# Attention: scores of two packs of the same branch and query block in one step, none in the next

## The chip, the cores and the metric

One of the NeuronCores of a Trainium2 chip runs the whole program; nothing is shared with another core. The metric is the time of one execution in microseconds on the device.

## The reference

The program is a trunk of four residual layers over 512 tokens of width 1024: sparse attention, a gated MLP over chunks, causal pooling, sparse attention again, each followed by a SwiGLU feed-forward block, and a final norm. The change touches the attention (layers 0 and 3). Its queries form 16 heads in 4 groups; each group has one head of keys and values for each of three branches:

```python
sc = einsum('bgpqd,bgnd->bgpqn', qb, k_cmp)       # compressed keys, 31 of them
p_c = softmax(where(valid_c, sc, NEG_INF))
ss = einsum('bgpqd,bgqnld->bgpqnl', qb, k_sel)    # selected blocks, causal
p_s = softmax(where(valid_s, ss, NEG_INF))
sw = einsum('bgpqd,bgkd->bgpqk', qb, kwb)         # sliding window, causal
p_w = softmax(where(valid_w, sw, NEG_INF))
o = gate0 * (p_c @ v_cmp) + gate1 * (p_s @ v_sel) + gate2 * (p_w @ v_w)
```

With 512 tokens, at most 16 blocks of 64 and a window of 512, the selected and the window branch both come to causal attention over all keys, each with its own keys and values.

## The kernel before, in words

The five engines each have an instruction list written out by hand; semaphores alone order them. Weights stream from HBM in blocks of 512 KB: SyncE loads a block, ScalarE copies it to `w_hi` (L563), VectorE subtracts to get `w_lo` (L915), so that each product of two float32 values is made of three fp32r matmuls (`mm3`). Four slots (`RING`) hold the blocks; a slot can be written when the matmuls that read it are done.

Attention works on items: 4 groups times 4 query blocks of 128 tokens, the last block (`t` = 3) first. An item is cut into packs: one pack of the compressed branch with four heads (`r` = 0), and then eight (head, branch) units, the selected branch first, in packs of 1 unit for `t` = 3 and 2, 2 units for `t` = 1, 4 units for `t` = 0. A unit of block `t` has 128 (t + 1) keys. So an item has 9, 9, 5 or 3 packs, a group 26, a layer 104.

A pack passes through a pipeline, one pack a step. In step s, PE makes the scores of pack s (`scores`, two matmuls a unit, high and low half of the keys, the query stationary), the transposes of the probabilities of pack s - 2 (`turn`, L1736), and the products with the values of pack s - 3 (`products`); after some steps it also transposes an item's finished output (`turn_out`, L1766). Scores lie in two PSUM banks by turns. VectorE takes the scores plus the mask, with the maximum of each row (`maximum`: L1222 with its reading of the accumulator; three operations L1209, L1212, L1215 for a compressed pack). ScalarE takes the exponent (L772; L767 for a compressed pack), and copies the transposed probabilities from PSUM (`copy_pack`, L759) for the products. VectorE also normalises finished sums (L1242 to L1247 for two branches, L1257 to L1262 for the third), takes the low halves of later queries (L1192) and of the output (L1271). GpSimd adds the branches. VectorE's list for step s begins with the maximum of pack s, ScalarE's with the copy of pack s - 2 and then the exponent of pack s.

Before a score is written, its bank must have been read: the scores of pack p wait for the maximum of pack p - 2:

```python
wait_past(pe, max_ready, p0 + p - 1)
```

The first four steps are laid between the matmuls of the value projection (`values`, four weight blocks): steps 0 and 1 after its second block, steps 2 and 3 after its third, and the rest follows the fourth:

```python
values(B + V, range(4, 8), {1: first_packs, 2: next_packs}, done=val_done)
rest()
```

On VectorE the maxima of packs 0 and 1 stand behind the split of the weight block three ahead and the queries' low halves of item 2; those of packs 2 and 3 behind the next split, whose slot is the one that the value projection's third block leaves, and the low halves of item 3. After them it copies the four tiles of values out of PSUM (L1176), for which the first products wait.

All matmuls but the transposes have L1479 (`mm`) as their line. In the rows, `hid_hi` and `hid_lo` are the keys of the selected and window branch, `mix_hi` and `xs_hi` beside them are queries, `kc` the compressed keys, `tmp` and `vbd_all` values, `attn` scores and probabilities, `branch` sums and output.

Of the kernel before, what the change touches and what calls it, by code (L numbers as in the profile page):

```python
# [32 lines left out]
P = 128  # L33
# [3 lines left out]
TT = S // P  # L37
# [106 lines left out]
def t_of(i):  # L144

    return TT - 1 - i % TT


def packs_of_layer():

    out = []
    for i in range(ITEMS):
        n = HEADS_PER_PACK[t_of(i)]
        out += [(i, 0, 1)] + [(i, r, n) for r in range(1, 9, n)]
    return out


PACKS = packs_of_layer()  # L160
NPACKS = len(PACKS)
# [19 lines left out]
def units(p):  # L181

    i, r, n = PACKS[p]
    if t_of(i) == 0:
        return [(br, r // 2 + j) for j in range(2) for br in range(2)]
    return [((r + k - 1) // 4, (r + k - 1) % 4) for k in range(n)]


def pack_width(p):
    i, r, n = PACKS[p]  # L190
    return P if r == 0 else n * P * (t_of(i) + 1)


def score_bank(l0, p):

    return (l0 + p % 2) % RING


def turn_bank(l0, p):

    return (l0 + 2 + p % 2) % RING
# [7 lines left out]
def build(nc, x_in, positions, stream, params, consts, b_s, out, mixers=MIXERS):  # L209
    plan = Plan(mixers)  # L210
    ctx = ExitStack()
    with ctx:
# [11 lines left out]
        def sem(name):  # L224
            return ctx.enter_context(nc.semaphore(name))
# [45 lines left out]
        bank = [ctx.enter_context(nc.psum_tensor(f"bank{i}", [P, S], F32)) for i in range(4)]  # L271
# [6 lines left out]
        q_home = [mix_hi[:, 4:8, :], mix_hi[:, 4:8, :], xs_hi[:, 0:4, :], xs_hi[:, 0:4, :]]  # L278
# [5 lines left out]
        key_hi = hid_hi[:, :, :].rearrange("p (r g) t -> p r g t", r=2)  # L284
        key_lo = hid_lo[:, :, :].rearrange("p (r g) t -> p r g t", r=2)
# [17 lines left out]
        def f32(ap):  # L303
            return ap.bitcast(F32)
# [8 lines left out]
        def col(name, i):  # L313
# [36 lines left out]
        score_ready, max_ready, cmax_ready, prob_ready = (sem(n) for n in (  # L350
            "score_ready", "max_ready", "cmax_ready", "prob_ready"))
# [18 lines left out]
        def wait_copied(eng, a, p):  # L370

            if p >= 0:
                eng.wait_ge(pt_dve if BY_DVE[p] else pt_act,
                            a * (DVE_PACKS if BY_DVE[p] else ACT_PACKS) + rank(p))
# [1102 lines left out]
        def _(pe):  # L1477
            def mm(out_, w, v, start, stop):
                return nc.tensor.matmul(out_, w, v, start=start, stop=stop)  # L1479
# [139 lines left out]
            def nsa(l, a):  # L1619
# [59 lines left out]
                def turn_gates():  # L1679
# [4 lines left out]
                    last.then_inc(gate_turned, 1)  # L1684

                steps, rest = attention(l, a)

                def first_packs():
# [12 lines left out]
            def attention(l, a):  # L1701
                p0, i0, l0 = NPACKS * a, ITEMS * a, plan.out_block(l)

                def scores(p):

                    i, first, n = PACKS[p]
                    g, t = i // TT, t_of(i)
                    dst = bank[score_bank(l0, p)]
                    wait_past(pe, max_ready, p0 + p - 1)
                    if first == 0:  # L1710
                        pe.wait_ge(q_lo_ready, 2 * (i0 + i + 1))
                        for j in range(4):
                            mm(dst[:, bass.ts(j, 2 * NCMP)], q_home[g][:, j, bass.ts(t, P)],
                               kc[:, g, :, :].rearrange("p c n -> p (c n)"), j == 0, False)
                        last = mm(dst[:, 0:2 * P].rearrange("p (j c n) -> p j c n", j=4, c=2)[:, :, 0, :], ident_b[:, :],
                                  cmask_b[:, t, :].rearrange("p (j n) -> p j n", j=4), False, True)
                    elif t == 0:
                        for j in range(2):
                            q = q_home[g][:, units(p)[2 * j][1], 0:P]
                            both = dst[:, bass.ts(j, 2 * P)].rearrange("p (b w) -> p b w", b=2)  # L1720
                            mm(both, q, key_hi[:, :, g, 0:P], True, False)
                            last = mm(both, q, key_lo[:, :, g, 0:P], False, True)
                    else:
                        w = P * (t + 1)
                        for k, (br, j) in enumerate(units(p)):
                            q = q_home[g][:, j, bass.ts(t, P)]
                            mm(dst[:, bass.ts(k, w)], q, key_hi[:, br, g, 0:w], True, False)
                            last = mm(dst[:, bass.ts(k, w)], q, key_lo[:, br, g, 0:w], False, True)
                    last.then_inc(score_ready, 1)

                def turn(p):

                    pe.wait_ge(prob_ready, p0 + p + 1)
                    wait_copied(pe, a, p - 2)
                    for k in range(pack_width(p) // P):
                        last = nc.tensor.transpose(bank[turn_bank(l0, p)][:, bass.ts(k, P)], prob[:, p % 4, bass.ts(k, P)],  # L1736
                                                   ident[:, :])
                    last.then_inc(prob_t, 1)

                def products(p):  # L1740

                    i, first, n = PACKS[p]
                    g, t = i // TT, t_of(i)
                    wait_copied(pe, a, p)
                    if first == 0:
                        if i == 0:
                            pe.wait_ge(taken, plan.mix[l] + NSA_OUT)
                            pe.wait_ge(val_ones, a + 1)
                            pe.wait_ge(vbd_ready, 16 * (a + 1))
                        wait_past(pe, cs_scaled, i0 + i)  # L1750
                        last = mm(bank[4][:, 0:4 * VW], pt[:, p % 4, 0:P], vbd[g], True, True)
                    else:
                        if first == (5 if t else 1):
                            wait_past(pe, w_scaled, i0 + i)
                        for k, (br, j) in enumerate(units(p)):
                            for kb in range(t + 1):
                                last = mm(bank[5 + br][:, bass.ts(j, VW)], pt[:, p % 4, bass.ts(k * (t + 1) + kb, P)],
                                          val[:, kb, g + GROUPS * br, :], kb == 0, kb == t)
                    last.then_inc(pv_done, 1)
# [9 lines left out]
                def steps(lo, hi):  # L1769

                    for s in range(lo, hi):
                        if s < NPACKS:
                            scores(s)
                        if 0 <= s - TURN < NPACKS:
                            turn(s - TURN)
# [16 lines left out]
                def rest():  # L1792
                    for s in range(LATE, NPACKS + SUM_T):
                        steps(s, s + 1)
                        if s == LATE:
                            products(LATE - 1 - MULT)
                        if 0 <= s - MULT < NPACKS:
                            products(s - MULT)
                        for i in items_at(s, LAST_W, SUM_T):
                            if i < ITEMS - 1:  # L1800
                                turn_out(i)
                        if NPACKS <= s + 1 < NPACKS + MULT:
                            k = s + 1 - NPACKS
                            out_part(0, 2 * k, 2 * k + 2)
                    out_part(1, 0, MT - 2)
                    turn_out(ITEMS - 1)
                    out_part(2, 0, 2)
                    pe.wait_ge(o_lo_ready, i0 + ITEMS)
                    out_part(0, MT - 2, MT)
                    out_part(1, MT - 2, MT)  # L1810
                    out_part(2, 2, MT)

                return steps, rest

            def sgu(l):
# [86 lines left out]
            n = plan.norms - 1  # L1902
            pe.wait_ge(sq_step, FIRST_SQUARES + SQUARES * (n - 1) + 2 * MT - 3)
            for t in range(TT):
                last = mm(bank[5][:, 2 * t:2 * t + 2], work[:, 0, bass.ts(t, P)], f32(ones[:, 0:2]), True, True)
# [20 lines left out]
            for t in range(TT):  # L1926
                last = mm(bank[6][:, 2 * t:2 * t + 2], work2[:, 0, bass.ts(t, P)], f32(ones[:, 0:2]), True, True)
# [129 lines left out]
```

## Time and profile before

| what | value |
|---|---|
| median of 3 runs | 2392.85 us (2390.38 to 2394.16) |
| profiled execution | 2390.76 us, span 2388.4 us |
| TensorE matmuls (PE) | 2377.3 us busy, 100% of the span |
| weight loads (PEld) | 2008.9 us, 84% |
| VectorE (DVE) | 1334.7 us, 56% |
| ScalarE (ACT) | 900.6 us, 38% |
| GpSimd (POOL) | 308.5 us, 13% |
| mean granted clock of TensorE | 0.999 of full speed |

Busy time counts an engine as busy from the start to the end of an instruction; matmuls overlap, so a busy PE says nothing about the distance between two of them. That is read from the starts. The first attention begins near 133 us and ends near 313, the second lies from 1794 to 1975.

### The profile page before, as it was taken

The numbers are of one execution on the slowest core, as the hardware profiler recorded it, in microseconds if no ns is written. First come the engines' busy times: TensorE is split into PE (matmuls) and PEld (weight loads), VectorE is DVE, ScalarE is ACT, GpSimd is POOL, SyncE is SP. The second block draws the span as 40 slices with busy tenths as digits, with TensorE's granted clock in tenths as the row PEclk, the third lists the DMA queues.
The fourth block names the chain that finished last, engine by engine and source line by source line (L and its number), as shares of the span: only waits on it lengthen the run. The fifth ranks groups of instructions, "written<-read, shape, count | busy, mean of one in ns | idle before, by whom it ended". The sixth has DMA issues, their size and how long they took to land.

```text
span 2388.4 us, 33645 instructions
## 1 busy us (share of the span) xinstructions
PE 2377.3 (100%) x11808; PEld 2008.9 (84%) x11808; DVE 1334.7 (56%) x2198; ACT 900.6 (38%) x1374; POOL 308.5 (13%) x305
## 2 busy tenths in 40 slices
PE   9999999999999999999999999999999999999998
PEld 8889988888888888888888888888889998888887
DVE  8667765444465664343587644446766675534444
ACT  6267743222233432222333322223426783322223
POOL 2211140000030120000033000003421114000003
PEclk9999999999999999999999999999999999999999
DMA  4810013232333232322233223233560002223232
GB/s 157 222 54 2 2 62 106 88 106 88 106 106 106 89 106 88 106 97 97 93 101 105 98 89 104 89 105 106 136 191 27 2 2 88 97 88 106 88 104 90
DMA packets 64472, 220.56 MB, mean 92 GB/s; under 512 B 7664, under 2 KB 7792, under 8 KB 64368
## 3 DMA queue, kind: packets, MB, share of 16 engines
q1 hardware_dynamic: 58608, 209.09, 26.4%
q0 software_dynamic: 5184, 8.40, 1.7%
q10 hardware_dynamic: 576, 1.69, 0.2%
q8 instruction: 65, 1.06, 0.2%
q14 instruction: 39, 0.32, 0.0%
HBM read 208.65 MB, written 2.10 MB: 88 GB/s over the span
## 4 chain that ended last, share of the span: by engine, by line
PE 98%; DVE 1%; DMA 0%; issue 0%; ACT 0%; DVEq 0%; SPq 0%
PE bank L1479 95%; PE bank L1736 3%; DMA raw<-stream 0%; PE bank L1766 0%; DVE branch L1247 0%; DVE attn L1209 0%; DVE branch L1262 0%; DVE big L1472 0%; DVE nmax L1212 0%; DVE attn L1215 0%; DVE rden L1242 0%; ACT L579 0%; DVE rden L1244 0%; ACT w_hi L563 0%; DVE rden L1259 0%
## 5 line engine op out<-in xcount | busy, mean ns | idle before, releaser
L1479 PE MATMUL bank<-xs_hi,w_hi 128*128 128x512 f32 x1808 | 708.4, 392 | 0.5 <-DVE work L1093 0.4
L1479 PE MATMUL bank<-xs_hi,w_lo 128*128 128x512 f32 x1808 | 703.6, 389 | 0.0
L1479 PE MATMUL bank<-xs_lo,w_hi 128*128 128x512 f32 x1808 | 703.5, 389 | 0.0
L915 DVE TENSOR_TENSOR w_lo<-raw,w_hi 128x1024 fp32r<-128x1024 f32 x372 | 473.2, 1275 | 236.8 <-ACT w_hi L563 232.5
L563 ACT ACTIVATE w_hi<-raw 128x1024 fp32r<-128x1024 f32 x373 | 391.9, 1051 | 444.8 <-PE bank L1479 239.5
L1479 PEld LDWEIGHTS bank<-xs_hi,w_hi 128*128 128x128 f32 x1808 | 339.4, 188 | 72.0 <-issue 2.2
L1479 PEld LDWEIGHTS bank<-xs_lo,w_hi 128*128 128x128 f32 x1808 | 339.4, 188 | 70.9 <-issue 1.0
L1479 PEld LDWEIGHTS bank<-xs_hi,w_lo 128*128 128x128 f32 x1808 | 339.3, 188 | 70.8
L1479 PE MATMUL bank<-hid_hi,w_hi 128*128 128x512 f32 x720 | 280.6, 390 | 0.0
L1479 PE MATMUL bank<-hid_lo,w_hi 128*128 128x512 f32 x720 | 280.1, 389 | 0.0
L1479 PE MATMUL bank<-hid_hi,w_lo 128*128 128x512 f32 x720 | 280.1, 389 | 0.0
L982 DVE TENSOR_TENSOR x<-bank,x 128x512 f32 (+1 forms) x128 | 88.4, 691 | 303.3 <-PE bank L1479 303.2
L481 POOL TENSOR_TENSOR work<-x 128x512 f32<-128x512 f32 x8 | 15.5, 1943 | 1466.4 <-DVE x L982 1382.2
L629 ACT ACTIVATE hid_hi<-tmp 128x512 f32 (+1 forms) x88 | 55.6, 632 | 388.3 <-DVE tmp L1026 388.3
L1222 DVE CUSTOM_DVE_ANT_0 attn<-bank,causal_b 128x512 f32<-128x512 f32 (+3 forms) x256 | 118.8, 488 | 86.6 <-PE bank L1479 85.9
L1479 PE MATMUL bank<-tmp,attn 128*128 128x65 f32 x1280 | 163.4, 269 | 1.3 <-DVE branch L1262 1.3
L1479 PEld LDWEIGHTS bank<-tmp,attn 128*128 128x128 f32 x1280 | 157.0, 192 | 4.0 <-issue 2.5
L1479 PEld LDWEIGHTS bank<-hid_hi,w_hi 128*128 128x128 f32 x720 | 135.1, 188 | 29.1 <-DVE hid_lo L1031 1.3
L615 ACT ACTIVATE tmp<-tmp 128x512 f32<-128x512 f32 x88 | 55.6, 632 | 273.7 <-DVE tmp L1017 273.7
L1479 PEld LDWEIGHTS bank<-hid_hi,w_lo 128*128 128x128 f32 x720 | 135.1, 188 | 28.2
L1479 PEld LDWEIGHTS bank<-hid_lo,w_hi 128*128 128x128 f32 x720 | 135.1, 188 | 28.0
L1022 DVE TENSOR_TENSOR tmp<-bank,rstat 128x512 f32<-128x512 f32 x88 | 60.8, 690 | 142.5 <-PE bank L1479 142.5
(206 smaller groups left out, 2719.6 us busy)
## 6 DMA issues: line engine op xcount, KB each, us to landing
raw<-stream SPq DMA_DIRECT2D x371, 512.0 KB, 3.2
w_f<-stream SPq DMA_DIRECT2D x18, 512.0 KB, 3.8
hid_hi<-mix_hi POOLq DMA_DIRECT2D x32, 128.0 KB, 6.6
hid_lo<-mix_hi POOLq DMA_DIRECT2D x32, 128.0 KB, 6.6
x<-x_in SPq DMA_DIRECT2D x8, 256.0 KB, 8.5
out<-big SPq DMA_DIRECT2D x8, 256.0 KB, 2.7
raw<-stream ACTq DMA_DIRECT2D x2, 512.0 KB, 7.6
big<-consts SPq DMA_DIRECT2D x1, 640.0 KB, 9.7
```

The source lines that it names most:

```text
L481: gp.tensor_tensor(work[:, 0, :], x[:, 0, :], x[:, 0, :], ALU.mult).then_inc(sq_step, 1)
L563: nc.scalar.activation(w_hi[:, slot, :], raw[:, k, :], ACT.Copy).then_inc(w_hi_ready, 1)
L615: nc.scalar.activation(tmp[:, 1, :], tmp[:, 0, :], ACT.Silu).then_inc(silu_ready, 1)
L629: nc.scalar.activation(hid_hi[:, bass.ds(i * 2 + k, 1), :], tmp[:, 3:4, :], ACT.Copy).then_inc(hid_hi_ready, 1)
L915: nc.vector.tensor_tensor(w_lo[:, slot, :], raw[:, k, :], f32(w_hi[:, slot, :]), ALU.subtract).then_inc(w_lo_ready, counted(b))
L982: nc.vector.tensor_tensor(tile(x, m), bank[slot][:, :], tile(x, m), ALU.add).then_inc(taken, 1)
L1022: nc.vector.tensor_tensor(tmp[:, 2, :], bank[(slot + 1) % RING][:, :], rrow, ALU.mult).then_inc(taken, 1)
L1222: last = nc.vector.tensor_tensor_reduce(out=prob[:, p % 4, bass.ts(j, w)], in0=bank[score_bank(l0, p)][:, bass.ts(j, w)], in1=causal_b[:, ...
L1479: return nc.tensor.matmul(out_, w, v, start=start, stop=stop)
L1736: last = nc.tensor.transpose(bank[turn_bank(l0, p)][:, bass.ts(k, P)], prob[:, p % 4, bass.ts(k, P)], ident[:, :])
```

## The change

For a pack of the selected or window branch with `t` > 0 whose number within its branch is even, PE makes its scores and those of the next pack in one step, and no scores in the next step. The pair waits for the maximum of the pack before it. Transposes, products, all other engines and all operands stay as they were.

```diff
+def with_next(p):
+
+    i, r, n = PACKS[p]
+    return r > 0 and t_of(i) > 0 and (r - 1) // n % 2 == 0
 ...
+                def scores_of_two(p):
+
+                    i = PACKS[p][0]
+                    g, t = i // TT, t_of(i)
+                    w = P * (t + 1)
+                    pe.wait_ge(max_ready, p0 + p)
+                    for d in range(2):
+                        dst = bank[score_bank(l0, p + d)]
+                        for k, (br, j) in enumerate(units(p + d)):
+                            q = q_home[g][:, j, bass.ts(t, P)]
+                            mm(dst[:, bass.ts(k, w)], q, key_hi[:, br, g, 0:w], True, False)
+                            last = mm(dst[:, bass.ts(k, w)], q, key_lo[:, br, g, 0:w], False, True)
+                        last.then_inc(score_ready, 1)
 ...
                     for s in range(lo, hi):
-                        if s < NPACKS:
+                        if s < NPACKS and with_next(s):
+                            scores_of_two(s)
+                        elif s < NPACKS and not (s and with_next(s - 1)):
                             scores(s)
                         if 0 <= s - TURN < NPACKS:
                             turn(s - TURN)
```

## Rows read from the trace of the kernel before

**Rows 1.** The chain that ended last, share of the span by engine.

```profile
PE 98%; DVE 1%; DMA 0%; issue 0%; ACT 0%; DVEq 0%; SPq 0%
```

**Rows 2.** Busy us (and instructions) of each engine by window, first attention, then clock.

```profile
150.00:312.00 162.00, 160.77 (x1311) 153.04 (x1309) 110.41 (x421) 125.46 (x278) 21.79 (x30) 1.00 0.01 1
```

**Rows 3.** Timeline of PE, item of block 3: start us, us, instruction, count.

```profile
228.09 1.00 PE L1479 MATMUL bank<-tmp,attn 128*128 128x65 f32 x8
228.93 0.39 PE L1766 MATMUL bank<-ident,branch 128*128 128x128 f32 x2
...
231.82 1.00 PE L1479 MATMUL bank<-tmp,attn 128*128 128x65 f32 x8
232.64 0.48 PE L1479 MATMUL bank<-hid_hi,xs_hi 128*128 128x512 f32 x1
232.95 0.39 PE L1479 MATMUL bank<-hid_lo,xs_hi 128*128 128x512 f32 x1
233.18 0.49 PE L1736 MATMUL bank<-ident,attn 128*128 128x128 f32 x3
```

**Rows 4.** Timeline of all engines, steps 0 and 1 of the first attention.

```profile
134.13 0.20 PEld L1479 LDWEIGHTS bank<-hid_hi,mix_hi 128*128 128x128 f32 x1
...
137.49 0.29 DVE L1215 TENSOR_TENSOR attn<-attn,nmax 128x128 f32<-128x128 f32 x1
```

**Rows 5.** Timeline of all engines, an item of block 3, two waits of PE's loads.

```profile
226.51 0.97 PEld L1479 LDWEIGHTS bank<-tmp,attn 128*128 128x128 f32 x8 [0.43 <-issue]
...
229.58 0.69 DVE L1247 TENSOR_TENSOR branch<-bank,rden 128x512 f32<-128x512 f32 x1
...
230.38 0.30 PEld L1479 LDWEIGHTS bank<-vbd_all,attn 128*128 128x128 f32 x2 [0.41 <-issue]
```

**Rows 6.** Timeline of all engines, steps 2 and 3 of the first attention.

```profile
140.46 1.06 ACT L563 ACTIVATE w_hi<-raw 128x1024 fp32r<-128x1024 f32 x1 [0.65 <-PE bank L1479]
...
140.66 0.27 PE L1736 MATMUL bank<-ident,attn 128*128 128x128 f32 x1
140.66 0.19 PEld L1479 LDWEIGHTS bank<-hid_hi,mix_hi 128*128 128x128 f32 x1
...
144.33 0.08 DVE L1222 DVE_READ_ACCUMULATOR2_ANT nmax<- 128x1 f32 x1
...
147.37 0.75 DVE L1176 TENSOR_SCALAR tmp<-bank,rstat 128x512 f32<-128x512 f32 x1 [0.36 <-PE bank L1479]
```

**Rows 7.** Timeline of all engines, first pair of block 3, second of block 1.

```profile
225.04 0.19 PEld L1479 LDWEIGHTS bank<-hid_hi,xs_hi 128*128 128x128 f32 x1
...
225.36 0.29 DVE L1215 TENSOR_TENSOR attn<-attn,nmax 128x128 f32<-128x128 f32 x1
...
257.05 0.19 PEld L1479 LDWEIGHTS bank<-hid_hi,xs_hi 128*128 128x128 f32 x1
...
257.47 0.08 DVE L1222 DVE_READ_ACCUMULATOR2_ANT nmax<- 128x1 f32 x1
```

**Rows 8.** Timeline of all engines, block 1: a copy and the products' load after it.

```profile
255.84 0.49 ACT L759 ACTIVATE attn<-bank 128x384 f32<-128x384 f32 x1
...
256.39 0.74 PEld L1479 LDWEIGHTS bank<-tmp,attn 128*128 128x128 f32 x6
```

**Rows 9.** Busy time by window as in rows 2, end of the kernel.

```profile
2380.00:2382.00 2.00, 1.54 (x15) 1.30 (x12) 1.68 (x5) 1.60 (x3) 0.00 (x0) 1.00 0.03 11
...
2385.00:2386.00 1.00, 0.00 (x0) 0.00 (x0) 0.00 (x0) 0.00 (x0) 0.00 (x0) 0.94 1.00 381
```

**Rows 10.** Busy time by window as in rows 2, warm-up at the start.

```profile
2.00:4.00 2.00, 2.00 (x11) 2.00 (x10) 0.00 (x0) 1.49 (x2) 0.22 (x3) 1.00 0.69 148
4.00:6.00 2.00, 2.00 (x12) 2.00 (x11) 0.00 (x0) 0.00 (x0) 0.00 (x0) 1.00 0.90 246
...
8.00:10.00 2.00, 2.00 (x20) 2.00 (x19) 1.38 (x2) 1.96 (x3) 0.00 (x0) 1.00 1.04 407
```

## The prediction

> **What bounds the kernel now.** I read the chain that ended last first: PE has 98% of it, so a microsecond added to or taken from PE's own sequence is one at the end [rows 1]. Then the busy time of the stretch in which the first attention runs: PE 160.77 of 162 us, VectorE 110.41, ScalarE 125.46 [rows 2]. The two helpers have about a quarter of their time free on average, so the second question is whether each of their results is ready when PE's new order asks for it. For that I read the timeline, at the start of the attention and over one group of four items; the second attention runs the same instructions in the same order, so each sum below counts twice.
>
> **What the change moves.** Of 104 packs per layer 80 form 40 pairs (four in an item of query block 3 or 2, two in one of block 1, none in block 0). PE's operands and matmuls are the same; the second pack's scores move one step up, ahead of the first step's transposes and products. No DMA is issued by the moved code. The wait grows: the scores of pack p wanted the maximum of pack p-2, now the pair wants that of p-1. While PE stands in that wait, everything behind it stands too: the transposes, the products, and the value matmuls among which the first steps are laid.
>
> **Term 1, entering scores (gain).** After products a score's first matmul takes 0.31 us to its second, and the second 0.23 to the next work (232.64, 232.95, 233.18 in [rows 3]). A second pack that follows a first pack's scores pays 0.23 twice, so 0.08 goes. The transposes that then follow products directly start 0.84 after the first product, as the output's transposes do, where scores start after 0.82 (228.09 to 228.93 and 231.82 to 232.64 in [rows 3]); some 0.03 comes back. Net 0.05. Of 40 second packs in a layer 20 followed products: 1.0 us a layer. The other 20 follow the output's transposes, a compressed pack's product or the value matmuls; no row prices them, 0 to 0.05 each, I take 0, since the entry there has other work in it.
>
> **Term 2, the first pair of a layer (loss).** Step 1 scores packs 1 and 2 and now waits for the maximum of pack 0. PE is ready to load the first score's weights at 134.13; VectorE ends that maximum at 137.49 + 0.29 = 137.78, because it stands behind a split of weights and the queries' low halves in VectorE's queue [rows 4]. From a VectorE end to PE's load some 0.12 pass (in a later wait, 229.58 + 0.69 = 230.27 to the load at 230.38 in [rows 5]). So the load comes at 137.90, 3.77 late, and pack 2's 0.46 stands ahead of the next value matmuls: these start 4.23 later.
>
> **Term 3, the second pair (loss).** Step 3 scores packs 3 and 4 and waits for the maximum of pack 2. That looks free, since pack 2 is scored long before. But VectorE reaches this maximum only behind the split of the weight block whose slot those value matmuls free: ScalarE's copy of that block is released by PE at 140.46, VectorE follows, and the maximum ends at 144.33 + 0.08 = 144.41 [rows 6]. With the value matmuls 4.23 later the whole chain is: 148.64. PE's load, at 140.66 before, comes at 148.76, 8.10 late; with pack 4's 0.46 the following value matmuls start 8.56 late. Pack 4's scores are then missing in step 4, but there the products wait for the copy of the last values (147.37 + 0.75), which hangs on the end of the value matmuls in either order [rows 6], so nothing comes back. Term 2 and 3: 8.56 a layer. Bounds: if VectorE could reach both maxima early, 0; with a further 0.9 for scores that no longer cover a wait, 9.5. I take 8.56; the chain is read step by step.
>
> **Term 4, the rest of the pairs.** Per group of four items (blocks 3, 2, 1, 0), late by VectorE's end + 0.12 against PE's load:
> - after a compressed pack, whose maximum is three operations: block 3, 225.36 + 0.29 against 225.04, 0.72 [rows 7]; read in the same way, block 2 0.16 and block 1 0.58. Sum 1.46.
> - second pair of block 1: 257.47 + 0.08 against 257.05, 0.61 [rows 7], and one place of block 2, 0.10. The pack waited for is now scored a step earlier, VectorE's other work is not: between 0 and 0.71, I take 0.35. All other places have 0.01 to 0.2 in hand.
> - ScalarE's copies: in a step without scores the products come 0.46, 0.35 or 0.47 sooner after their transposes (block 3, 2, 1). In the worst place the copy ends at 255.84 + 0.49 = 256.33 and the products' load at 256.39 waited already [rows 8]: 0.48 more. One other place of block 1 is short by 0.24, three of block 2 by 0.02, 0.15 and 0.15; block 3 has 0.3 left. Sum 1.04.
> - two waits before go: PE's loads stood idle 0.43 and 0.41 for the normalisation by VectorE [rows 5], and now a second pack's scores of 0.46 stand ahead of each: -0.84.
> - entries, 5 of term 1: -0.25.
>
> Together 1.76 a group; the layer's first group (its block 3 is in terms 2 and 3, and it has none of the covered waits) 0.16 + 0.58 for the compressed packs, 0.26 (half of 0.42 and 0.10) for the next line, 0.44 for copies (0.02, 0.15, 0.13, 0.14), less 0.25: 1.19. A layer: 1.19 + 3 x 1.76 = 6.5. Bounds: 0, if helpers that are a quarter idle catch up everywhere, and 12.8 with every lateness in full and nothing covered.
>
> **Sum.** Twice (8.56 + 6.5) = 30.1 us. The profiled execution took 2390.76 (span 2388.4 and 2.4 around it), 2.1 below the median of the runs, inside their 2390.38 to 2394.16: 2420.9; I predict 2421.
>
> **The clock.** The two waits of terms 2 and 3 leave PE idle for about 3.6 us (134.4 to 138.0) and 4.1 us (144.7 to 148.8), twice each. At the end of the kernel PE's work stops at 2381.5 and the granted clock is 1.00 until it falls in 2385 to 2386 (0.94), 4.3 us later [rows 9]. So neither wait is quite as long as that one. The Trainium skill, "TensorE: Matmul & The Clock Gate", Part 1, says that the default state is throttled, that activity releases it and that idleness brings 1.2 GHz back; by that rule each of these waits could cost more than its length. This trace agrees that idleness lowers the clock, and shows it at one place only.
>
> **Rivals.**
> - The clock falls to 1.2 GHz in one or more of the four long waits. Price: at the start the warm-up ran 11 and 12 matmuls in 2 us and later 20 [rows 10], so for some 5 to 7 us nearly half of the time was lost; 2.6 us each. One to four: 2424 to 2431. For: waits of 3.6 and 4.1 against 4.3. Against: both are shorter.
> - Only the starts cost. VectorE and ScalarE catch up inside the groups, and the covered waits and entries are all that is left there: 2390.8 + 17.1 - 2 = 2406. For: the free quarter in [rows 2]. Against: the lateness in [rows 7] comes from VectorE's own queue at that place, not from its mean.
> - The other side: no new wait bites anywhere, because the maxima run as soon as their scores, now earlier, are there. Then term 1 twice (2.0) and the covered 0.84 in three groups of two layers (5.0) are gained: 2384, faster. It decides from the point at which the waits sum to under 7 us. Against: the first maximum, of pack 0, is not scored any earlier, and it is 3.77 late on the row itself.
> - The pairs are dearer than read, since lateness on VectorE adds to lateness on ScalarE: up to 2 x (8.56 + 12.8) = 42.7, 2434.
>
> **How the numbers follow.** Forecast (2412 to 2428) 0.70; clock falls 0.13; only the starts 0.07; other side 0.06; dearer 0.04. The range 2410 to 2434 holds the forecast, the clock and most of the dearer case, and leaves out the two rivals below. A change of under 0.2% (4.8 us) can't be told from none here. Faster has most of the other-side case, 0.04, and the same 0.02 for waits that just balance it; slower 0.94.
>
> **What would show it.** In the timeline of the changed kernel, an idle PE of 3.6 and 4.1 us, ended by VectorE's L1215 and L1222, at the start of either attention; the second kind between two parts of the value matmuls. PE waits for L1215 at the first pair of nearly every item, 0.2 to 0.7 us each; for ScalarE's L759 in blocks 2 and 1. No waits for L1262 and L1247 in the middle groups. Score pairs spaced 0.23 throughout, and no granted clock under 1.00 in the attention. It is wrong if the start of an attention is not some 8.5 us longer, or if the stretch from pack 5 on is not 5 to 8 us longer.

## The result and the profile after

| | kernel before | changed kernel |
|---|---|---|
| median of the runs | 2392.01 us (4 runs, 2390.38 to 2394.16) | 2424.27 us (4 runs, 2423.56 to 2425.81) |
| ratio to before | | 1.0136 (95%: 1.0122 to 1.0149) |
| profiled execution, span | 2390.76, 2388.4 | 2425.81, 2423.7 |
| PE busy | 2377.3 | 2393.4 |
| mean granted clock | 0.999 | 0.994 |

The change costs 32 us. The time is 3 us from the predicted 2421. But the way to it is not the one forecast: term 4 is little more than half of its forecast, and the clock, which the likeliest case left at full speed, fell four times.

The chain that ended last, in the changed kernel, against [rows 1]: PE has 96% instead of 98%, and VectorE and ScalarE have a larger part in it.

```profile
PE 96%; DVE 2%; ACT 1%; issue 1%; DMA 0%; DVEq 0%; SPq 0%; ACTq 0%
```

Where the time went is read from three marks on PE in each attention: the first compressed score, the first compressed product (end of the stretch with the value matmuls), and the last transposes of the output. In the first attention they stand at 133.68, 148.22 and 318.96 before, and at 133.79, 161.97 and 336.54 after: 13.6 us are lost between the first two and 3.8 from there to the last. The second attention loses 13.9 and 3.8. The 17.5 and 17.7 of the two attentions and some 0.1 elsewhere make the 35.3 us between the spans.

**The start.** The timeline of all engines in the changed kernel (start us, us, instruction, idle before it and what ended it), which answers to [rows 4, 6]; six lines were added to the file above these, so L1215 is now L1221 and L1222 is L1228; below the new function it is twenty, so L1736 is L1756 and L1766 is L1786:

```profile
134.24 0.23 PE L1485 MATMUL bank<-cmask_b,ident_b 128*128 128x128 bf16 x1
...
137.60 0.29 DVE L1221 TENSOR_TENSOR attn<-attn,nmax 128x128 f32<-128x128 f32 x1
137.95 0.29 PEld L1485 LDWEIGHTS bank<-hid_hi,mix_hi 128*128 128x128 f32 x1 [3.61 <-DVE attn L1221]
...
146.98 0.27 PE L1756 MATMUL bank<-ident,attn 128*128 128x128 f32 x1
147.24 1.06 ACT L569 ACTIVATE w_hi<-raw 128x1024 fp32r<-128x1024 f32 x1 [6.57 <-PE bank L1485]
...
151.10 0.08 DVE L1228 DVE_READ_ACCUMULATOR2_ANT nmax<- 128x1 f32 x1
...
151.24 0.29 PEld L1485 LDWEIGHTS bank<-hid_hi,mix_hi 128*128 128x128 f32 x1 [4.35 <-DVE nmax L1228]
```

The two waits are where they were forecast, ended by the two operations that were forecast, and nearly as long: PE's matmuls stand still for 3.5 us (from 134.24 + 0.23 to 137.95) and 4.0 us (from 146.98 + 0.27 to 151.24), where 3.6 and 4.1 were forecast; its loads, which run ahead, are idle 3.61 and 4.35 us. At the start of the second wait the value matmuls have ended and freed a weight slot; ScalarE's copy follows at 147.24, and 3.9 us after the start of that copy VectorE's maximum of pack 2 is done.

What came with them is in the windows of the same stretch (us from the span's start; time, busy us and instructions of PE, PEld, DVE, ACT, POOL, then the granted clock):

```profile
134.50:137.90 3.40, 0.00 (x0) 0.00 (x0) 2.98 (x6) 3.33 (x9) 0.00 (x0) 0.81 0.19 39
138.00:143.40 5.40, 5.40 (x13) 4.24 (x14) 0.70 (x2) 2.02 (x3) 0.00 (x0) 0.50 0.15 62
143.60:147.00 3.40, 3.40 (x17) 2.73 (x15) 0.00 (x0) 0.00 (x0) 0.00 (x0) 1.00 0.00 0
147.30:151.20 3.90, 0.00 (x0) 0.00 (x0) 2.77 (x5) 1.99 (x4) 0.00 (x0) 0.88 0.12 26
151.30:157.00 5.70, 5.70 (x16) 4.53 (x17) 1.00 (x4) 1.84 (x3) 0.00 (x0) 0.50 0.18 71
1817.00:1822.70 5.70, 5.70 (x14) 4.44 (x15) 0.70 (x2) 1.99 (x3) 0.00 (x0) 0.50 0.14 55
1830.50:1836.40 5.90, 5.90 (x16) 4.73 (x17) 1.22 (x4) 1.83 (x3) 0.00 (x0) 0.50 0.19 75
```

The clock falls to the lower of its two levels, 1.2 GHz, inside each wait, and stays there for 5.5 and 5.8 us of work afterwards: 13 matmuls in 5.4 us, against 17 in 3.4 us when it is back. The last two windows are the work after the two waits of the second attention: 0.50 there too.

**The groups.** Timeline of all engines in a middle group (blocks 1, 0 and the next block 3), which answers to [rows 5, 7, 8]:

```profile
227.39 0.19 PEld L1485 LDWEIGHTS bank<-hid_hi,mix_hi 128*128 128x128 f32 x1 [0.35 <-DVE attn L1221]
...
230.71 0.19 PEld L1485 LDWEIGHTS bank<-hid_hi,mix_hi 128*128 128x128 f32 x1 [0.45 <-DVE nmax L1228]
...
235.21 0.97 PEld L1485 LDWEIGHTS bank<-tmp,attn 128*128 128x128 f32 x8 [0.35 <-ACT attn L765]
...
241.43 0.19 PEld L1485 LDWEIGHTS bank<-hid_hi,xs_hi 128*128 128x128 f32 x1 [0.69 <-DVE attn L1221]
241.44 0.50 PE L1485 MATMUL bank<-hid_hi,xs_hi 128*128 128x512 f32 x1 [0.28 <-DVE attn L1221]
...
241.77 0.39 PE L1485 MATMUL bank<-hid_lo,xs_hi 128*128 128x512 f32 x1
242.00 0.40 PE L1485 MATMUL bank<-hid_hi,xs_hi 128*128 128x512 f32 x1
...
242.23 0.39 PE L1485 MATMUL bank<-hid_lo,xs_hi 128*128 128x512 f32 x1
242.46 0.60 PE L1756 MATMUL bank<-ident,attn 128*128 128x128 f32 x4
...
242.90 1.00 PE L1485 MATMUL bank<-tmp,attn 128*128 128x65 f32 x8
...
243.74 0.28 PE L1756 MATMUL bank<-ident,attn 128*128 128x128 f32 x1
```

In a run of products a load starts 0.08 before the end of the one ahead of it (eight of 0.19 in 0.97), so an idle of 0.35 or 0.45 behind products is a lateness of 0.43 or 0.53. The first pair of block 1 is late by 0.43, its second by 0.53, the first of block 3 by 0.63 (less than its 0.69 by the few hundredths that a load waits behind a compressed product in any case), and one run of products by 0.35 for ScalarE's copy. The lower half shows what the change was to gain: four score matmuls, 0.33 and then 0.23 apart, transposes, and products that are followed by transposes after 0.84 us, as forecast. The waits of [rows 5] for L1247 and L1262 (now L1253 and L1268) are gone; no load waits for these lines between 161.5 and 332 us.

Which block pays can be read from the starts of the compressed scores on PE (`kc`), one for each item. In the middle groups, from one such start to the next, block 3 takes 15.8 us instead of 16.1, block 2 12.9 as before, block 1 8.4 instead of 7.4, and block 0, into whose steps the last packs of block 1 reach, 5.6 instead of 5.3. So the loss is in block 1, and block 3 gains.

### The profile page after: what moved, and what is told of

It reads as the page before. It is cut to its first block, busy times and chain, and to the rows that moved or that the text cites. A ratio compares the mean times of both kernels' runs of the same rounds, so it can differ in the third digit from the quotient of the medians.

```text
span 2423.7 us, 33645 instructions
## 1 busy us (share of the span) xinstructions
PE 2393.4 (99%) x11808; PEld 2018.4 (83%) x11808; DVE 1331.5 (55%) x2198; ACT 894.5 (37%) x1374; POOL 309.7 (13%) x305
## 3 DMA queue, kind: packets, MB, share of 16 engines
q10 hardware_dynamic: 576, 1.69, 0.2%
q8 instruction: 65, 1.06, 0.2%
## 4 chain that ended last, share of the span: by engine, by line
PE 96%; DVE 2%; ACT 1%; issue 1%; DMA 0%; DVEq 0%; SPq 0%; ACTq 0%
PE bank L1485 93%; PE bank L1756 3%; DMA raw<-stream 0%; DVE attn L1228 0%; PE bank L1786 0%; DVE attn L1215 0%; ACT w_hi L569 0%; ACT attn L778 0%; DVE attn L1221 0%; DVE nmax L1218 0%; DVE mix_hi L1198 0%; DVE w_lo L921 0%; ACT attn L765 0%; DVE big L1478 0%; DVE xs_hi L1198 0%
## 5 line engine op out<-in xcount | busy, mean ns | idle before, releaser
L1228 DVE CUSTOM_DVE_ANT_0 attn<-bank,causal_b 128x512 f32<-128x512 f32 (+3 forms) x256 | 117.1, 487 | 82.8 <-PE bank L1485 81.6
L765 ACT ACTIVATE attn<-bank 128x512 f32<-128x512 f32 (+2 forms) x208 | 106.5, 512 | 98.4 <-PE bank L1756 96.8
```

The source lines that it names most:

```text
L765: nc.scalar.activation(pt[:, p % 4, 0:w], bank[turn_bank(l0, p)][:, 0:w], ACT.Copy).then_inc(pt_act, 1)
L1228: last = nc.vector.tensor_tensor_reduce(out=prob[:, p % 4, bass.ts(j, w)], in0=bank[score_bank(l0, p)][:, bass.ts(j, w)], in1=causal_b[:, ...
```

## The experiments

The first four tell the start from the groups, and the waits from the clock. `EARLY` is 2 and `LATE` is 4: steps 0 and 1, and steps 2 and 3, are the ones laid between the value matmuls. The kernel before took 2390.47 us beside them and 2390.82 beside the last three.

**Pairs from pack 5 on.** Half of the change by itself.

```diff
 def with_next(p):
     i, r, n = PACKS[p]
-    return r > 0 and t_of(i) > 0 and (r - 1) // n % 2 == 0
+    return p > LATE and r > 0 and t_of(i) > 0 and (r - 1) // n % 2 == 0
```

> Pairs only from pack 5 on; the first four steps as in the kernel before. Theory (the cost is 13.7 us at the start of each attention and 3.9 us over the rest): the starts are as before, PE never idles over 1 us in the attention, the granted clock stays 1.00, and 2 x 3.9 us remain: about 2400. Rival (the waits in the groups only come from helpers that the long waits at the start have displaced): nothing remains, 2391 or a little less. Rival (most of the cost is in the groups): above 2410.

Measured: 2398.67 us, ratio 1.0033 (1.0021 to 1.0046), 8.2 us over before. By the three marks the starts lose nothing (under 0.1 us), the rest 3.8 in each attention. The windows of the start show PE busy throughout, at full clock:

```profile
133.00:148.00 15.00, 15.00 (x76) 12.32 (x74) 9.70 (x21) 10.03 (x18) 0.00 (x0) 1.00 0.25 81
```

The groups lose the same 3.8 us whether the start is disturbed or not.

**Only the first two pairs of each layer.** The other half.

```diff
-    return r > 0 and t_of(i) > 0 and (r - 1) // n % 2 == 0
+    return p < LATE and r > 0 and t_of(i) > 0 and (r - 1) // n % 2 == 0
```

> Only the two pairs (1, 2) and (3, 4) of each layer; all later packs one a step as before. Theory: both long idle stretches of PE (about 3.5 and 4.0 us) and the half clock after each stay, so 2 x 13.7 us: about 2419. Rival (start and groups depend on each other, the later pairs share the loss): 2424 as with all pairs, or under 2410.

Measured: 2417.09 us, ratio 1.0110 (1.0093 to 1.0126), 26.6 over before. With the 8.2 of the other half that is 34.8; the whole change has 32.3 by the medians and 35.3 by the profiled spans. Within that spread the halves add up. The start lost 12.6 us in the first attention and 13.8 in the second; in the first, the clock was at its lower level for part of the work only (mean 0.62 from 137.7 to 141, 0.97 from 141.5 on), so that what the fall costs varies from one wait to another.

**The waits filled with work.** The waits stay, but PE is busy in them: 30 and 34 matmuls in the profile's count (a float32 matmul shows as two).

```diff
                     w = P * (t + 1)
+                    if p < LATE:
+                        for _ in range(15 if p < EARLY else 17):
+                            mm(bank[turn_bank(l0, 1)][:, 0:P], ident[:, :], ident[:, :], True, True)
                     pe.wait_ge(max_ready, p0 + p)
```

> The changed kernel with 15 and 17 matmuls of 128 x 128 on the identity put in front of the wait of the first and the second pair of each layer, into a bank that is free there; their result is not used. PE works where it idled. Theory (the clock's fall cost 5.1 us a layer on top of the waits): the granted clock is 1.00 throughout, the waits still end with VectorE's maxima, and the time is 10 us less than that of the changed kernel: about 2414. Rival (work at half clock is hidden, because the second wait is shortened by what the first lost): 2422 to 2424.

Measured: 2415.82 us, ratio 1.0105 (1.0088 to 1.0122), 25.4 over before, where the changed kernel is 32.3 over: 6.9 less by the medians, 10.6 by the profiled spans (2413.1 against 2423.7). The windows of the start:

```profile
134.60:137.90 3.30, 3.30 (x32) 3.30 (x31) 2.70 (x6) 3.25 (x8) 0.00 (x0) 1.00 0.12 21
138.10:143.40 5.30, 5.23 (x24) 4.28 (x24) 0.77 (x3) 2.21 (x3) 0.00 (x0) 1.00 0.21 77
```

The clock stays at 1.00, and 24 matmuls stand where 13 did. Both waits still end with VectorE's maxima (the same run's timeline):

```profile
138.23 0.19 PEld L1485 LDWEIGHTS bank<-hid_hi,mix_hi 128*128 128x128 f32 x1 [0.26 <-DVE attn L1221]
...
148.98 0.19 PEld L1485 LDWEIGHTS bank<-hid_hi,mix_hi 128*128 128x128 f32 x1 [0.38 <-DVE nmax L1228]
```

Between the first two marks 8.4 us are lost in either attention. So in the profiled execution the start is 8.4 us that come with the waits and 5.2 to 5.5 us (13.6 or 13.9 less 8.4) of half clock after it. The share of the clock differs between executions: the changed kernel's four ran at a mean of 0.994 (2425.81 and 2424.96 us) and 0.996 (2423.56 and 2423.57), and by the medians it is 3.5 us a layer.

**VectorE's maxima earlier.** The changed kernel, with VectorE's list reordered at the start of the attention.

```diff
                 for j in range(4):
+                    if j == 2:
+                        attention(l, a, 0, 1)
                     if j == 3:
-                        attention(l, a, 0, EARLY)
+                        attention(l, a, 1, EARLY + 1)
                     split_after(B + V + j, (B + V + j) % RING)
                     queries_low(a, j)
-                attention(l, a, EARLY, LATE)
+                attention(l, a, EARLY + 1, LATE)
```

> The changed kernel with VectorE's list reordered at the start: the maximum of pack 0 before the split and query halves that it stood behind, the maxima of packs 1 and 2 before the next split. Nothing else moves. Theory (VectorE's order makes both long waits): the first wait shrinks from 3.5 to about 1.3 us (three operations of the compressed maximum right after its scores), the second goes, the clock stays 1.00; the start costs some 2.4 us a layer and the groups 3.9: about 2404. Rival (the waits hang on the weight blocks or on ScalarE, not on VectorE's order): above 2418.

Measured: 2402.12 us, ratio 1.0048 (1.0031 to 1.0064), 11.7 over before and so 21 less than the changed kernel. VectorE in its timeline (its lines two further down):

```profile
134.26 0.42 DVE L1217 TENSOR_REDUCE attn<-bank 128x128 f32<-128x256 f32 x1 [2.73 <-PE bank L1487]
134.72 0.29 DVE L1220 TENSOR_REDUCE nmax<-attn 128x4 f32<-128x128 f32 x1
135.04 0.29 DVE L1223 TENSOR_TENSOR attn<-attn,nmax 128x128 f32<-128x128 f32 x1
135.25 1.22 DVE L921 TENSOR_TENSOR w_lo<-raw,w_hi 128x1024 fp32r<-128x1024 f32 x1
...
138.01 0.69 DVE L1230 CUSTOM_DVE_ANT_0 attn<-bank,causal_b 128x512 f32<-128x512 f32 x1
138.62 0.08 DVE L1230 DVE_READ_ACCUMULATOR2_ANT nmax<- 128x1 f32 x1
```

The maximum of pack 0 now ends at 135.33 instead of 137.89 and the split follows it; that of pack 2 ends at 138.70 instead of 151.18, long before it is asked for. PE is idle for 1.2 us once and 0.45 later, the clock stays at full speed, and the start loses 1.8 us. The order of VectorE's list made both waits.

**Which pairs cost in the groups.** The edit is against the kernel with pairs from pack 5 on. Of the 38 pairs of a layer from pack 5 on, the 11 that follow a compressed pack are left out, and 27 stay (these are the "27 pairs a layer less 11" of the expectation).

```diff
-    return p > LATE and r > 0 and t_of(i) > 0 and (r - 1) // n % 2 == 0
+    return p > LATE and r > 1 and t_of(i) > 0 and (r - 1) // n % 2 == 0
```

> Pairs only from pack 5 on, and never the first pair after a compressed pack: 27 pairs a layer less 11. Theory (the waits for the three-operation maximum are 0.63, 0.10 and 0.43 us of the 1.06 us a group that the groups lost): these go, with them the cover of one wait (0.44) and three entries; block 1's second pair (0.53) and some copies stay. About 0.4 us a group: 3 us over the kernel before, 2393 to 2394. Rival (the helpers are late everywhere, another pair waits in their place): 2398, as with all pairs from pack 5 on.

Measured: 2395.05 us, ratio 1.0019 (1.0010 to 1.0028), 4.2 us over before; more than 3, but near half of the 8.2. The pairs left out cost 4 us. What is left stands in block 1 (timeline of all engines):

```profile
216.09 0.19 PEld L1485 LDWEIGHTS bank<-hid_hi,mix_hi 128*128 128x128 f32 x1 [0.51 <-DVE nmax L1228]
...
220.59 0.52 PEld L1485 LDWEIGHTS bank<-tmp,attn 128*128 128x128 f32 x4 [0.35 <-ACT attn L765]
```

The pair there waits 0.59 for VectorE, a little more than with its first pair in place, and the products soon after it 0.35 for ScalarE. Between the starts of the compressed scores, block 1 and block 0 still take 0.6 and 0.3 us more in a middle group than before, block 2 the same, and block 3 0.4 less.

**Pairs in block 3 alone.** Where the helpers have most in hand; the version that the experiments point to. The edit is against the run before it.

```diff
-    return p > LATE and r > 1 and t_of(i) > 0 and (r - 1) // n % 2 == 0
+    return p > LATE and r > 1 and t_of(i) == 3 and (r - 1) // n % 2 == 0
```

> Pairs only in query block 3, from pack 5 on and without the first after the compressed pack. Theory (a pair without a wait saves 0.05 us of entry where products stood before it, and the pair of packs 3 and 4 of an item covers the 0.44 us wait for the normalisation): 3 x 0.44 and 5 x 0.05 a layer, 3 us faster than the kernel before, about 2387.5. Rival (entry is worth nothing and the cover is paid back by a wait of the pair itself): 2390 to 2391, no difference.

Measured: 2388.03 us (11 runs), ratio 0.9989 (0.9980 to 0.9998): 2.8 us faster than before, and so some 35 faster than the changed kernel. The interval ends just under 1; by the marks the gain is 1.2 us in each attention, while the span of the one profiled execution is 1.6 us shorter. PE's loads in an item of block 3:

```profile
226.75 0.97 PEld L1485 LDWEIGHTS bank<-tmp,attn 128*128 128x128 f32 x8 [0.43 <-issue]
...
230.09 0.59 PEld L1756 LDWEIGHTS bank<-ident,attn 128*128 128x128 f32 x4
230.64 0.30 PEld L1485 LDWEIGHTS bank<-vbd_all,attn 128*128 128x128 f32 x2
```

Against [rows 5]: the first wait stays (no pair is in front of it), the second, 0.41 before the compressed product, is gone, as forecast.

**The same with the first pair.** The edit is against the run before it.

```diff
-    return p > LATE and r > 1 and t_of(i) == 3 and (r - 1) // n % 2 == 0
+    return p > LATE and r > 0 and t_of(i) == 3 and (r - 1) // n % 2 == 0
```

> As the kernel with pairs in query block 3 alone, with the first pair after the compressed pack as well. Theory: each of three items a layer pays 0.63 for the maximum of the compressed pack and gets back the other normalisation wait of 0.44 and an entry of 0.05, and its next pair then waits too (0.53 in the changed kernel): 0.1 to 0.7 an item, 1 to 4 us slower than without these pairs, 2388.5 to 2391.5. Rival (the first pair's wait is what the following steps would have waited anyway): the same as without, within 0.5 us.

Measured: 2388.63 us (11 runs), ratio 0.9991 (0.9982 to 1.0000), 0.6 us behind the one without. Both normalisation waits are gone, and one of 0.63 stands in their place; the pair after it starts behind its predecessors without a wait:

```profile
225.71 0.19 PEld L1485 LDWEIGHTS bank<-hid_hi,xs_hi 128*128 128x128 f32 x1 [0.69 <-DVE attn L1221]
...
229.10 0.19 PEld L1485 LDWEIGHTS bank<-hid_hi,xs_hi 128*128 128x128 f32 x1
```

So the first pair nearly pays for itself (0.63 against 0.44 and an entry). By 0.6 us the medians can't tell the two kernels apart; the marks agree with the order (1.1 against 1.2 us gained in each attention).

## Why the prediction was right, and where it was not

By terms, for one layer:

| term | forecast | measured | read from |
|---|---|---|---|
| 2 and 3, waits of the first two pairs | 8.56 | 8.4 | first two marks, waits filled with work |
| the clock | 0 (rival: 2.6 for each of two falls) | 5.2 to 5.5 (3.5 by the medians) | the same, against the changed kernel |
| 4, the other pairs, with term 1 | 6.5 | 3.8 | last two marks, also with the start undisturbed |
| sum | 15.1 | 17.5 | |

By the prediction's own signs it is wrong twice over: the start of an attention is 13.6 us longer and not some 8.5, and the stretch from pack 5 on is 3.8 us longer and not 5 to 8.

- **Terms 2 and 3** are right in place, releaser and size, and the reordered list shows their cause. The 0.16 too much is about twice the 0.06 by which the hand-over was put too high: VectorE ends at 137.60 + 0.29 and 151.10 + 0.08 in the changed kernel, PE's loads start at 137.95 and 151.24, which is 0.06 and not 0.12 later.
- **The clock** is the step that failed. The prediction read from [rows 9] that a fall comes 4.3 us after PE's last work and set the two waits just below that. One place can't give a bound, and that place itself varies: at the end of the kernel with filled waits the clock falls 2.6 us after PE's last work (end at 2406.33, mean 0.73 from 2408.5 to 2409.5), at the end of the kernel with pairs in block 3 alone 4.9 us after it (end at 2380.01, mean 0.72 from 2384 to 2386). In the changed kernel, in the first wait PE ended at 134.47, and a mean of 0.81 over 3.4 us puts the fall 1.3 us before 137.9, that is 2.1 us after PE's end; in the second, 0.88 over 3.9 us puts it near 150.3, 3.0 after. The rival's price was right for the profiled execution: 2.6 a fall from [rows 10], 2.7 measured. (The clock column of [rows 10] says 1.00, since the trace has no clock record before 6.8 us; that the warm-up ran at the lower level was read from its count of matmuls alone.) With a chance of 0.13 it was put too low. The rule of the Trainium skill ("TensorE: Matmul & The Clock Gate", Part 1: activity releases the throttle, idleness brings it back) spoke for that rival, and the trace of the changed kernel agrees with it, at four places with a clock of 0.50 in the work after each wait.
- **Term 4** was right in its places and too large by 2.6 us. In a middle group the waits for maxima were forecast as 1.81 and are 0.63, 0.10, 0.43 and 0.53, 1.69; the choice of a middle value for block 1's second pair (0.31 of 0.61) was too low, since nearly all of its lateness came. The three values after compressed packs (0.72, 0.16 and 0.58) were too high; 0.06 of each is the hand-over again, and the rest, 0.03 and 0.09 in blocks 3 and 1, is not explained. The copies were forecast as 1.04 and are 0.72: 0.35 in front of one run of products and 0.08 to 0.12 in front of four others. They were read one by one from the old order, as though PE came to them on time; that PE had just waited for VectorE, which gave ScalarE time, would explain the difference, but no run tests it. The rest is the covered waits, 1.0 instead of 0.84, since two of 0.06 for copies, seen before in every group, are in the 0.72 already. 1.69 + 0.72 - 1.0 - 0.25 = 1.16; the group takes 1.06 longer.
- **Term 1**: the spacing of 0.23 and the 0.84 are as forecast. Its size of 0.05 a pair was not measured alone. The pairs in block 3 alone gained 2.8 us by the medians and 2.4 by the marks where 3 were expected of cover and entries together.

The sum is near the time by luck: two errors of opposite sign nearly cancel. In the profiled execution the clock added some 10.6 us, the groups took 5.3 less than forecast and the waits of the starts 0.4 less: 2420.9 + 10.6 - 5.3 - 0.4 is 2425.8, and it took 2425.8. Of the rivals "only the starts cost" was wrong in that the groups do lose 3.8, and "the other side" gave its point correctly: where no pair waits, the covered wait does make the kernel faster.

## What to carry to other kernels

When work on the bounding engine is moved earlier, the wait that moves with it must be read from the queue of the engine that it waits for, at that place: here the result was late not for lack of time on VectorE but because it stood behind two other pieces of work there, and moving two packs' maxima up in VectorE's list took away 21 of the 32 us. A wait on TensorE can cost more than its length: each wait of 3.5 or 4.0 us in the profiled execution was followed by work at the lower clock, which cost 2.7 us more, while the wait of 1.2 us that the reordered list left was not, and matmuls put into the waits kept the clock up. And a pipeline that hands over one pack a step has a slack for each handover; pairing halves the number of handovers, but it paid only where that slack was there, which here is block 3; block 2 came out even, block 1 lost.

## What the hardware did that was not expected

The granted clock fell 2.1 and 3.0 us after TensorE's last matmul in the first attention of the changed kernel, and from 2.6 to 4.9 us after it at the ends of the kernels. In the run with only the first two pairs, TensorE began again at 137.50 and the clock fell only then: by the windows (0.62 from 137.7 to 141, which is 2.5 us at the lower level) at about 138.5. So the length of a wait alone doesn't tell when the clock falls; what decides is not told by these runs. After each fall in the changed kernel 5.5 to 6.0 us of dense matmuls ran at 1.2 GHz before the clock rose; in that run's first attention it was some 3.4 us (2.5 before 141, the rest up to 141.9). Matmuls with unneeded results, put into the waits, kept it at 1.00.
